# Zero-buffer matmuls and moved copies in the first phase, new queue places for the last head pair, FFN 1 groups between output-projection tiles

**Profiler page.** One profiled execution on the slowest core, in us unless ns is written; L12 is line 12 of the kernel. 1 busy time (PEld: TensorE's weight loads), 2 busy tenths in 40 slices (PEclk: granted clock), 3 DMA queues, 4 the chain that ended last, 5 costly groups with the idle time before them and its releaser, 6 DMA issues.

```text
span 1171.4 us, 20743 instructions; the slowest of 8 cores (1161.0 to 1171.4 us)
## 1 busy us (share of the span) xinstructions
PE 1100.8 (94%) x7192; PEld 566.4 (48%) x7304; DVE 733.1 (63%) x1224; ACT 528.8 (45%) x771; POOL 149.4 (13%) x259
## 2 busy tenths in 40 slices
PE   4899999999788999899999999799999999999996
PEld 2566656665454445444444444344444444444442
DVE  5767777778676544764445456787783258774417
ACT  4467887788776763122211235564321134332021
POOL 3301000001012340000000012440000031000002
PEclk9899999999899999999999999999999999999999
DMA  8667978787712409886777879975466459548433
GB/s 220 191 157 138 182 150 155 129 162 138 134 19 58 72 14 130 108 218 181 194 200 181 224 210 264 303 217 189 157 194 210 166 170 308 187 145 267 150 109 143
DMA packets 95336, 197.55 MB, mean 169 GB/s; under 512 B 39169, under 2 KB 55681, under 8 KB 90370
## 3 DMA queue, kind: packets, MB, share of 16 engines
q1 hardware_dynamic: 86082, 154.28, 43.5%
q0 software_dynamic: 9152, 41.95, 23.3%
HBM read 194.11 MB, written 56.62 MB: 214 GB/s over the span
## 4 chain that ended last, share of the span: by engine, by line
PE 84%; issue 4%; DMA 4%; ACT 3%; DVE 3%; POOL 1%; SPq 1%; DVEq 0%; ACTq 0%; POOLq 0%
PE pst L195 84%; DMA sb_xt<-x 2%; DMA sb_gfin<-gains 2%; ACT sb_Et L643 1%; PE pst L199 1%; ACT sb_Lr L714 1%; DVE sb_ybT L719 0%; ACT sb_Lr L716 0%; DVE sb_PT L655 0%; DVE sb_xo L1014 0%; POOL sb_st L1002 0%; DVE sb_yaT L889 0%; ACT sb_junk L1004 0%; SPq L1082 0%; ACT sb_merged L1025 0%
## 5 line engine op out<-in xcount | busy, mean ns | idle before, releaser
L643 ACT ACTIVATE sb_Et<-pst 128x1024 bf16<-128x1024 f32 (+1 forms) x160 | 150.5, 975 | 36.1 <-PE pst L195 22.0
L195 PE MATMUL pst<-sb_r,sb_hid 128*128 128x512 bf16 x626 | 138.4, 379 | 0.7
L655 DVE TENSOR_TENSOR sb_PT<-sb_Et,sb_EB 128x1024 bf16<-128x1024 bf16 (+2 forms) x200 | 109.6, 566 | 36.6 <-ACT sb_Et L643 27.8
L195 PE MATMUL pst<-sb_hT,sb_wqk 128*128 128x512 bf16 x483 | 117.1, 387 | 11.7 <-ACT sb_hT L504 8.5
L950 ACT ACTIVATE sb_sg<-pst,sb_small 128x512 f32<-128x512 f32 x64 | 44.0, 687 | 174.9 <-DVE sb_merged L960 64.0
L195 PE MATMUL pst<-sb_merged,sb_r 128*128 128x512 bf16 x504 | 121.4, 381 | 0.6 <-issue 0.2
L195 PE MATMUL pst<-sb_hT,sb_wg 128*128 128x512 bf16 x502 | 115.4, 379 | 0.5
L1096 ACT ACTIVATE sb_sn<-pst 128x512 f32<-128x512 f32 x96 | 56.7, 597 | 99.3 <-PE pst L195 99.3
L195 PEld LDWEIGHTS pst<-sb_r,sb_hid 128*128 128x128 bf16 x640 | 62.6, 98 | 75.5
L195 PE MATMUL pst<-sb_TB,sb_r 128*128 128x512 bf16 x375 | 92.2, 379 | 0.5
L954 DVE SCALAR_TENSOR_TENSOR sb_sg<-sb_sg,pst 128x512 f32<-128x512 f32 x32 | 22.0, 686 | 92.2 <-PE pst L195 92.2
(11 more groups left out here) (118 smaller groups left out, 1596.3 us busy)
## 6 DMA issues: line engine op xcount, KB each, us to landing
w_bf<-w POOLq DMA_DIRECT2D x32, 512.0 KB, 8.6
sb_PB<-w_bf SPq DMA_DIRECT2D x32, 512.0 KB, 7.5
w_comb<-sb_PB SPq DMA_DIRECT2D x32, 512.0 KB, 9.3
sb_r<-w_comb SPq DMA_DIRECT2D x32, 512.0 KB, 4.2
sb_r<-w_comb SPq DMA_DIRECT2D x16, 1024.0 KB, 5.1
sb_r<-w_bf SPq DMA_DIRECT2D x32, 384.0 KB, 4.0
sb_r<-w_bf SPq DMA_DIRECT2D x12, 1024.0 KB, 5.0
sb_xt<-x SPq DMA_DIRECT2D x16, 512.0 KB, 13.8
```

The source lines that it names most:

```text
L195: e.matmul(out, lhsT=l, rhs=r, start=st, stop=sp, skip_group_check=True))
L643: P.act(lambda e: e.activation(out=et[:, :, 0:W], in_=psall[:, sb:sb + 2, 0:W], func=AF.Exp, scale=0.125), 2 * W, [], [et.key()], [sb, sb ...
L655: P.dve(lambda e: e.tensor_tensor(out=o, in0=i0, in1=i1, op=ALU.mult), n, rk, [pt.key()], rate=2, name="mask")
```

**Timings so far.**

| what | value |
|---|---|
| median of 3 runs | 1171.45 us (1170.54 to 1171.7) |
| the profiled execution | 1172.93 us, span of its slowest core 1171.4 us |
| spans of the eight cores | 1161.0 to 1171.4 us, mean granted clock 0.988 to 0.993 |
| busy, slowest core | PE 1100.8 us (94%), DVE 733.1 (63%), ACT 528.8 (45%), POOL 149.4 (13%) |

**Task.**

```python
# x: (8, 2048, 1024) float32; D_MODEL 1024, 16 heads of 64, D_FF 4096
h = rms_norm(x, norm_mix_pre)
u_a, v_a, q, k, v_b, g_a, g_b = split(h @ w_in)               # each 1024 wide
y_a = chunked_spatial_gating(gelu(u_a), gelu(v_a), ...)       # chunks of 128, 8 groups
y_b = dilated_attention_mixture(q, k, v_b)                    # windows (128,1) (512,4) (2048,16), ALiBi
merged = (sigmoid(g_a + b0) * (y_a @ w_a_proj) + sigmoid(g_b + b1) * (y_b @ w_b_proj))
x = x + rms_norm(merged @ w_out, norm_mix_post)
h = rms_norm(x, norm_ffn_pre)
f = square(relu(h @ w_ff1)) @ w_ff2
x = x + rms_norm(f, norm_ffn_post)
```

**Patch.** PE gets matmuls on a zeroed buffer (`keep`): 6 before the gain broadcast, 16 before the first transposition, 4 between the first four, 6 before the first K projection, 4 before a later transposition. The chain of the first phase is reordered (`v0`, `v1` ahead of `k1`), and the copies of the transposed tiles are dealt out anew (even tiles ACT, odd tiles DVE). The weights of the last head pair get a buffer of their own (`wqk2`, in the place of `stgV0`) and are loaded in head pair 6; `load_eb` is issued earlier, `wva` gets an earlier place in POOL's queue, and four `conv` entries move from head pair 5 to later stages. In the first FFN half, eight of the sixteen FFN 1 groups go between the last eight output-projection tiles, on banks 0 and 1, with buffers `sne` of their own and four ring slots; output-projection tile 6 uses banks 0 and 1, and from tile 5 on transpositions alternate between banks 2 and 3.

```diff
+    wqk.append(buf("wqk2", 64 * K, [8, 256]))
...
+    warm = buf("warm", 106.5 * K, [512])
+    P.pool(lambda e: e.memset(warm[:], 0.0), 0.3, [], [warm.key()], prio=-3000)
+
+    def keep(n):
+        return P.pe([(ps(2), warm[:, 0:128], warm[:], True, True, 512, False)] * n, [warm.key()], [2], prio=-3000.0)
+
+    seq, gmm = [keep(6)], []
...
     def load_wqk(hp, prio, after=None):
-        d = hp % 2
+        d = hp % 2 if hp < NHP - 1 else 2
...
-        if n in (1, 3, 5, 7, 9, 11, 13, 14):
+        if n % 2 == 0:
             P.act(lambda e, i=i, pbf=pbf: e.activation(out=hT[:, :, 128 * i:128 * i + 128], in_=pbf.rearrange("p (k t) -> p k t", k=8),
...
-    seq = trs[0:4]
-    for nm in "k0 t4 q0 t5 t6 t7 k1 v0 t8 q1 t9 v1 t10 v2 t11 k2 v3 t12 q2 t13 v4 t14 t15 v5 k3 q3 v6 v7".split():
+    seq += gmm
+    for nm in ("w16 t0 w4 t1 w4 t2 w4 t3 w6 k0 t4 q0 t5 w4 t6 v0 t7 v1 k1 t8 q1 t9 t10 v2 t11 v3 k2 t12 q2 t13 t14 v4 t15 v5 "
+               "k3 q3 v6 v7").split():
         n = int(nm[1:])
-        if nm[0] == "t":
+        if nm[0] == "w":
+            seq.append(keep(n))
+        elif nm[0] == "t":
             seq.append(trs[n])
...
-            load_eb(hp + 1, b0 + 50, anchor[0] or gate[15])
-            if hp < NHP - 2:
+            load_eb(hp + 1, b0 - 10, anchor[0] or gate[15])
+            if hp < NHP - 3:
                 load_wqk(hp + 2, b0 + 60)
+            elif hp == NHP - 2:
+                load_wqk(hp + 1, b0 - 30)
...
-            if hp < 6:
+            if hp < 5:
                 P.prio = b0 + (11 + 3 * c) * 5 + 1
                 conv.pop(0)()
...
-    hTc = [buf(f"hTc{i}", o * K, [8, 128]) for i, o in enumerate((64, 66, 68, 70, 92, 104, 160, 198, 200, 202))]
+    hTc = [buf(f"hTc{i}", o * K, [8, 128]) for i, o in enumerate((68, 70, 92, 104, 160, 64, 66, 198, 200, 202))]
...
-              [], [wva.key((2 * q, 2 * q + 2))], prio=M0 - 80 + q)
+              [], [wva.key((2 * q, 2 * q + 2))], prio=M0 - 180 + q)
...
-        if conv:
-            P.prio = U0 + 10 * g + 4
-            conv.pop(0)()
+        P.prio = U0 + 10 * g + 4
+        conv.pop(0)()
...
+        if conv:
+            P.prio = G0 + 20 * cb + 12
+            conv.pop(0)()
...
-        bb = ((4, 5), (6, 7))[i % 2]
+        bb = (0, 1) if i == 6 else ((4, 5), (6, 7))[(i + (i > 6)) % 2]
...
-        bk = 3
+        bk = 3 if i <= NEARLY else 2 + i % 2
...
+    sne = [buf(f"sne{i}", (108 + 2 * i) * K, [512], F32) for i in range(8)]
+    NMIX = 8
...
-        i = ring[0] % NRING
+        i = ring[0] % NRING if ring[0] >= NMIX else ring[0] % 4
...
-        p = LS - 5
+        p = LS - 5 if s else F0 + 4 * 7 + 1.5
...
-            tp0 = LS + 7 * g
+            mix = s == 0 and g < NMIX
+            g0, gd = (F0 + 4 * (8 + g) - 1.5, 0.5) if mix else (LS + 7 * g, 3)
+            tp0 = g0 + 25 if mix else g0
...
-            bs = bset[0] % 4
-            bset[0] += 1
+            bs = 0 if mix else bset[0] % 4
+            bset[0] += 0 if mix else 1
...
-            s1, u2, u3 = [sn[(3 * g + j + 8) % 12] for j in range(3)]
+            s1, u2, u3 = [sne[(3 * g + j) % 8] if mix else sn[(3 * g + j + 8) % 12] for j in range(3)]
...
-                P.prio = LS + 7 * g + 3 * j
+                P.prio = g0 + gd * j
```

More of the change, by code:

```diff
@@ L459, in build_nc @@
     P.dma("sp", lambda e: e.dma_start(out=grow[0:1, :], in_=gains_d[0:1, :]), 4e3, "c2", [], [grow.key()], prio=-2001)
+    warm = buf("warm", 106.5 * K, [512])
[3 more added lines that the diff above has]
+    seq, gmm = [keep(6)], []
     for hf in range(2):
-        P.pe([(ps(6 + hf), ones1[0:1, :], grow[0:1, 512 * hf:512 * hf + 512], True, True, 2048, False)], [ones1.key(), grow.key()], [6 + hf])
+        gmm.append(P.pe([(ps(6 + hf), ones1[0:1, :], grow[0:1, 512 * hf:512 * hf + 512], True, True, 2048, False)], [ones1.key(), grow.key()],
+                        [6 + hf]))
         P.dve(lambda e, hf=hf: e.tensor_copy(out=gbc[:, 512 * hf:512 * hf + 512], in_=ps(6 + hf)), 512, [],
@@ L541, in proj_qk @@
                 bk = pbank()
-                first.append(P.pe([(ps(bk), wqk[d][:, kc, 128 * j:128 * j + 128], hT[:, kc, 512 * w:512 * w + 512], kc == 0, kc == 7, 512, False)
-                                   for kc in range(8)], [wqk[d].key(), hTw[w]], [bk]))
+                wq = wqk[d if hp < NHP - 1 else 2]
+                first.append(P.pe([(ps(bk), wq[:, kc, 128 * j:128 * j + 128], hT[:, kc, 512 * w:512 * w + 512], kc == 0, kc == 7, 512, False)
+                                   for kc in range(8)], [wq.key(), hTw[w]], [bk]))
                 kk = dst[d].key((512 * w, 512 * w + 512))
@@ L1083, in build_nc, with mmp @@
                   f"rg{rs}b", [P.nkey(("w1c", g))], [wt.key((3, 7))], prio=tp0 - 59.9)
-            bs = bset[0] % 4
-            bset[0] += 1
+            bs = 0 if mix else bset[0] % 4
+            bset[0] += 0 if mix else 1
             ba, bb_ = 2 * bs, 2 * bs + 1
-            s1, u2, u3 = [sn[(3 * g + j + 8) % 12] for j in range(3)]
-            def mmp(j, m, r, bk, st, wt=wt):
+            s1, u2, u3 = [sne[(3 * g + j) % 8] if mix else sn[(3 * g + j + 8) % 12] for j in range(3)]
+            def mmp(j, m, r, bk, st, wt=wt, g0=g0, gd=gd):
                 f, kr = rhs[r]
-                P.prio = LS + 7 * g + 3 * j
+                P.prio = g0 + gd * j
                 P.pe([(ps(bk), wt[:, m, kc, :], f(kc), st and kc == 0, kc == 3, 512, False) for kc in range(4)], [wt.key(m), kr], [bk], name="ff1")
```

**Outcome.** New time over old: 0.9939, so faster.

The changed kernel took 1167.28 us (median of 6 runs, 1166.89 to 1171.22) beside 1172.39 us for the kernel before in the same comparison: a ratio of 0.9939, 95% interval 0.991 to 0.9968. By the medians it is faster by about 5 us, by the ratio by about 7, where 16 had been forecast.

What follows compares the result with a forecast made beforehand. PE, busy for 94% of the span, was taken to bound the kernel. First phase 5, last head pair 5 and output projection 6 us sum to 16 us off, 1155.5 us; predicted 1156 us, range 1146 to 1167.

Steps and rivals of the forecast that it cites:

- First phase: PE's chain from 34.57 us: 2.7 us lost to low clock, 3.8 us from two moved V blocks, DVE takes some back; 5 us.
- the zero-buffer matmuls fill idle PE time and should keep the clock up: First phase, second window's K projection and the V block behind it: 2.7 us lost to the low clock.
- Last head pair: 300 to 350 us: PE idles 10.2 us, the clock costs about 3 more; earlier filler gains 5 us, ACT remaining a limit.
- an earlier wva and fewer conversions in the queue should give PE its filler in time: Last head pair: PE's 2.97 us wait before the matmul on wva taken for the transfer; claimed gain 5 us.
- strongest risk: New order puts an instruction before a late transfer (last pair's wqk or FFN 1 weights), PE stands 10 us twice; slower: 0.06.
- Output projection: 710 to 780 us: PE waits 4.82 us behind DVE's gfin load, idles 3.2 us behind full DVE; mixing gains 6 us.
- of about 11 us from 710 to 780 us: 6 us: Output projection: mixing in FFN 1 groups, needing less DVE per PE time, should level PE's waits and gain 6 us.

**Why the prediction was right about the direction and wrong about the size.**

The kernel was forecast to get 16 us faster (1156 us, range 1146 to 1167) and got about 5 us faster, 1167.28 us beside 1172.39. The main cause of the gain is the new order of PE's chain in the first phase: two V blocks (projections of V, 16 matmuls each) stand ahead of the second K projection, in time that PE spent waiting. With that one line alone changed the kernel took 1163.91 us, 0.9909 of the kernel before (0.9884 to 0.9933), and the eighth V block of the first phase was done at 60.2 us in place of 66.8. Everything else in the change together gave back some 3 us of it, by the medians.

- **First phase, forecast 5 us off.** Measured 3.9 (66.8 to 62.9 us at the end of the eighth V block, median of the cores). The forecast added 3.8 us for two moved V blocks and 2.7 us for the low clock, and took something off for DVE. These sizes were about right: the new order alone gained 6.6 us, and with it the second K projection ran at full speed (1.67 to 1.89 us) on all eight cores. The step that failed is "the zero-buffer matmuls fill idle PE time and should keep the clock up". They did lift the clock where they stood: the first K projection took 1.89 us on seven of the eight cores, where it had taken 3.5. Below are its line on the slowest core before and the same line after.

```profile
23.04 3.52 PE L195 MATMUL pst<-sb_hT,sb_wqk 128*128 128x512 bf16 x8 [4.06 <-ACT sb_hT L504]
...
22.77 1.89 PE L195 MATMUL pst<-sb_hT,sb_wqk 128*128 128x512 bf16 x8 [1.05 <-DVE sb_hT L516]
```

  But that gain was lost again before the second K projection. With the zero-buffer matmuls it started at 35.8 to 37.8 us and took 1.9 to 3.6 us; with them alone taken out it started at 33.2 to 34.8 us and took 1.67 to 1.89 us on every core, and the kernel took 1163.18 us. In the five kernels that have them the eighth V block was done at 62.0 to 62.9 us, in the two that have the new order without them at 59.6 and 60.2: they cost about 3 us. In their presence the host's scheduler put one more normalization on DVE in front of the copy that this projection waits for. And they stood in the wrong place for the clock: the wait that counts is the one in front of that projection, where none of them stands. In that stretch the windows view of the changed kernel's slowest core reads (length, then busy time and instructions of PE, PEld, DVE, ACT, POOL, then granted clock, DMA share, GB/s)

```profile
33.00:36.00 3.00, 0.19 (x2) 0.00 (x0) 2.56 (x4) 2.50 (x5) 2.54 (x5) 1.00 0.97 307
36.00:39.00 3.00, 2.61 (x10) 1.25 (x12) 2.90 (x3) 1.29 (x4) 2.38 (x4) 0.67 0.97 333
```

  PE works 0.19 us of three, and then the granted clock is 0.67 of 2.4 GHz over the next window, part of it at 1.2. Real work in the wait did both jobs in the kernel with the new order alone: it filled the wait and kept the clock. The Trainium skill's page "TensorE: Matmul & The Clock Gate", section "What's actually happening", says that the low clock is the resting state and that activity lifts it. This trace agrees: 2.61 busy us at 0.67 after the wait, and a granted clock of 1.00 again from 42 us on.

- **Last head pair, forecast 5 us off.** Measured none: from the end of pair 4 to the end of the u stage 194.6 us before and 194.9 after. The forecast took PE's 2.97 us wait in front of the first matmul on `wva` (the first weights of the gated mixer) for the transfer, and that was read rightly: on every core this matmul started within 2.1 us after the last piece landed. That piece did come earlier (278 in place of 300 us on the slowest core). The step that failed is "an earlier wva and fewer conversions in the queue should give PE its filler in time": it counted the filler that came earlier and not the one that now came later. The Q and K weights of the last pair moved into a buffer that lies over a third of `stgV0`, which PE still reads in pair 5, so that they were issued at 290 us on the slowest core, and PE had no projections to put between ACT's exponentials. Pairs 6 and 7 took 66.0 us against 60.1, and the matmuls on `wva` began at 315 to 324 us, later than the 306 to 313 of before. With that buffer moved to a free place, weights and `wva` both early, the two pairs still took 63.3 us: filler that is taken early is missing later. With the weights in the old buffer, and `wva` late again, they took 59.8 us, and the stretch to the end of the u stage 192.0 us. The price was also read from the slowest core: before, the two pairs took 62.8 and 65.0 us on it and one other core, and 60.1 to 60.5 on the other six. The prediction had named late weights of the last pair as its strongest risk and priced it 10 us; it cost 5.9 us in the two pairs, of which 2.6 came back after pair 7: there PE was busy to the end of the pair and the granted clock stayed at 1.00 over the next 20 us, where it was 0.91 with the weights in the old buffer (core 5). The 1176 us given for that risk do not add up as told: two stops of 10 us with only the first phase's 5 us kept make about 1186; 1176 is the whole forecast gain less 20.

- **What the new queue places gave on some cores.** In the kernel before, pair 5 took 37.5 us on the best core and 44.0 on the worst. There the load of `EB`, the table of the ALiBi factors, landed late. From the timeline of all engines, core 7 of the kernel before:

```profile
274.55 22.94 SPq L472 DMA_DIRECT2D sb_EB<-eb  x1
...
301.63 0.69 DVE L655 TENSOR_TENSOR sb_PT<-sb_Et,sb_EB 128x1024 bf16<-128x1024 bf16 x1 [5.14 <-DMA sb_EB<-eb]
```

  On that core the load of pair 6 landed 26.6 us after its issue, and DVE stood 5.14 us for it. With `load_eb` issued earlier and no conversions in pair 5 the same load landed 10.7 to 18.5 us after its issue on the eight cores, and pair 5 took 38.2 to 38.9 us on all of them. In every kernel with the new queue places pair 5 took 39.0 us at most, in the three without them 42.8 to 44.0 on the worst core. So the queue places took a stall from the slow cores and the new buffer put a longer pair 6 on all; the time is that of the slowest core, and the two about cancelled. That the stall went by the earlier issue rather than by the conversions is not shown: no run parts the two. The Trainium skill's page "DMA: Bandwidth & Descriptors", section "Issuing engines are not separate DMA queues", says that all issuing engines' transfers run on the same 16 DMA engines and interleave; the landing times, 10.7 us at the best and 26.6 us at the worst for the same 320 KB, go with that, and do not show it by themselves.

- **Output projection, forecast 6 us off.** Measured none: from the end of the gates to the start of the second half's FFN 2 348.4 us before, 348.3 after; and without the mixing, all else as changed, the kernel took 1167.35 us against 1167.28. The step that failed is "of about 11 us from 710 to 780 us: 6 us", which took the trace of the slowest core for the stage. Its 4.82 us stop behind the load of `gfin` (the gains of the last norm) was its own: DVE's wait for that load was 0.39 to 6.14 us from core to core, and on the best core PE idled 5.9 us in the whole stretch from the gates to the second half's FFN 2. After the change the best core idles 5.9 us there again: before, 3.2 us for `tp`, 1.3 for `xo`, 0.6 for `merged` and 0.4 for `xn`; after, 2.6 for `tp`, 1.7 for `sne`, 0.8 for `hid` and 0.3 for `xn`. The waits that went were replaced by waits on the mixing's own buffers (`sne`) and on `hid`. Two cores of the changed kernel took 351.8 and 353.8 us for the stretch; on the second PE waited 2.33 us for FFN 1 weights (`sb_r<-w_comb`).

**What to carry to other kernels.**

Before PE is kept busy with matmuls that compute nothing, look whether real work of the same chain can be put into the wait: here two blocks of 1.9 us moved ahead gained 6.6 us, and the empty matmuls cost 3.3 us, although they sped up the projection right behind them, because they changed the order and the times of the work around them. A new buffer is as early as the last reader of the place it lies in; look up that reader before counting what the load's earlier place in the queue will bring. And before a long wait in the slowest core's trace is counted as the price of a stage, read the same lines on two or three other cores: what stands on one core only may be a transfer's bad luck, and changing the stage leaves the others where they were.

**What the runs showed of the hardware that was not expected.**

The sixteen zero-buffer matmuls between the gain broadcast and the first transposition took 3.6 us on three cores of the changed kernel (3.62 to 3.63) and 5.2 to 6.4 us on the other five, in one and the same program. Where they were slow they ended at 12.6 to 14.8 us, and on four of these five cores the first transposition started at 14.1 to 14.7 us in place of about 12. In the first phase eight matmuls of this shape took 1.89 us at a granted clock of 1.00 and 3.57 us where it had fallen to 0.50; at that rate sixteen take 3.6 to 3.8 us at the upper level and about 7 at the lower, an estimate by which the five cores ran a part of the stretch at the lower one. A stretch that is meant to lift the clock is itself as long as the clock that it meets.
